# Eight attention heads taken in pairs instead of one by one, and a square root placed ahead of a weight split

**Trace summary.** The page is one execution under the profiler, slowest core; times in us unless marked ns, Lnnn a source line. Parts: engine busy times, 40 slices in busy tenths (PEclk is TensorE's granted clock), DMA queues, the critical chain, the costliest instruction groups (busy, mean ns, idle before and its releaser), DMA issues.

```text
span 1108.2 us, 12529 instructions
## 1 busy us (share of the span) xinstructions
PE 1071.2 (97%) x5130; PEld 497.9 (45%) x5130; DVE 338.0 (31%) x625; ACT 194.2 (18%) x336; POOL 37.8 (3%) x62
## 2 busy tenths in 40 slices
PE   9999999999999999999999898989898989898998
PEld 9887878633434343434343333333332424242432
DVE  5889867322212212122212121211121212031212
ACT  7676673400000000100000000000000000000000
POOL 1325000000000000000000000000000000000000
PEclk9999999999999999999999999999999999999999
DMA  9764459999999999999999999999999999999997
GB/s 358 305 216 143 133 223 425 394 429 426 437 430 428 433 430 435 428 426 429 430 433 434 431 433 431 429 434 432 432 432 428 435 433 432 432 429 432 428 423 285
DMA packets 25540, 438.66 MB, mean 396 GB/s; under 512 B 2976, under 2 KB 3232, under 8 KB 6432
## 3 DMA queue, kind: packets, MB, share of 16 engines
q1 hardware_dynamic: 24624, 431.45, 92.2%
q10 hardware_dynamic: 880, 6.69, 1.5%
HBM read 437.08 MB, written 1.05 MB: 395 GB/s over the span
## 4 chain that ended last, share of the span: by engine, by line
PE 70%; DMA 26%; ACT 1%; DVE 1%; issue 1%; SPq 1%; ACTq 0%
DMA ring<-in_expert_q 24%; PE bank L1008 22%; PE bank L1034 20%; PE bank L534 10%; PE bank L976 5%; PE bank L939 5%; PE bank L521 3%; PE bank L858 2%; PE bank L609 2%; DMA acc_r<-in_x 1%; PE bank L658 1%; DVE ring_s L1504 0%; PE bank L974 0%; ACT ring_s L1112 0%; PE bank L646 0%
## 5 line engine op out<-in xcount | busy, mean ns | idle before, releaser
L1008 PE MATMUL bank<-ring,feat_r 128*64 128x512 f32 x1536 | 346.4, 604 | 12.7 <-DMA ring<-in_expert_q 12.7
L1008 PEld LDWEIGHTS bank<-ring,feat_r 128*64 128x64 f32 x1536 | 107.9, 139 | 239.5 <-issue 217.4
L1034 PE MATMUL bank<-ring,feat_r 128*64 128x512 f32 x736 | 166.6, 596 | 5.6 <-DMA ring<-in_expert_q 5.0
L1901 DVE TENSOR_SCALAR late_r<-bank 128x512 f32<-128x512 f32 x32 | 22.1, 692 | 427.9 <-PE bank L1008 427.9
L1008 PE MATMUL bank<-pool_r,feat_r 128*64 128x512 f32 x512 | 119.6, 617 | 9.5 <-DMA pool_r<-in_expert_q 9.4
L534 PE MATMUL bank<-ring_s,feat_s 128*128 128x512 f32 (+2 forms) x396 | 121.4, 388 | 0.2 <-DVE ring_s L1504 0.2
L1448 ACT ACTIVATE late_r<-late_r 128x512 f32<-128x512 f32 x32 | 20.2, 630 | 469.1 <-DVE late_r L1901 469.1
L1034 PEld LDWEIGHTS bank<-ring,feat_r 128*64 128x64 f32 x736 | 51.6, 137 | 107.7 <-issue 101.4
L1925 DVE TENSOR_TENSOR acc_r<-bank,acc_r 128x512 f32<-128x512 f32 x64 | 44.3, 691 | 150.4 <-PE bank L976 150.4
L534 PEld LDWEIGHTS bank<-ring_s,feat_s 128*128 128x128 f32 x396 | 71.3, 188 | 13.7 <-issue 1.3
L1008 PEld LDWEIGHTS bank<-pool_r,feat_r 128*64 128x64 f32 x512 | 36.6, 141 | 85.0 <-issue 71.7
(11 more groups left out here) (229 smaller groups left out, 671.6 us busy)
## 6 DMA issues: line engine op xcount, KB each, us to landing
ring<-in_expert_q SPq DMA_DIRECT2D x58, 4096.0 KB, 26.9
pool_r<-in_expert_q SPq DMA_DIRECT2D x19, 4096.0 KB, 27.7
ring<-in_expert_q SPq DMA_DIRECT2D x16, 2048.0 KB, 13.3
ring<-in_head_w SPq DMA_DIRECT2D x23, 1024.0 KB, 5.0
ring<-in_expert_q SPq DMA_DIRECT2D x19, 1024.0 KB, 17.1
pool_r<-in_expert_q SPq DMA_DIRECT2D x7, 2048.0 KB, 15.9
pool_r<-in_expert_q SPq DMA_DIRECT2D x4, 1024.0 KB, 5.8
ring<-in_head_w SPq DMA_DIRECT2D x5, 768.0 KB, 13.2
```

Of the source, the lines that this page charges most:

```text
L1008: mm = pe.matmul(b[e * SLOTS:(e + 1) * SLOTS, :], xT[:, k, e * SLOTS:(e + 1) * SLOTS], w[:, e, g, :], start=(late and k == 0), stop=(k == ...
L1034: mm = pe.matmul(bank[4 + h][e * SLOTS:(e + 1) * SLOTS, :], aT[k // 4][:, k % 4, e * SLOTS:(e + 1) * SLOTS], w[:, q, e, :], start=(k == 0) ...
L1901: ts(glu, bank[2 * f][:], LIMIT, None, ALU.min).then_inc(sem(f"glu_ready{f}"), 1)
```

**Old kernel.**

- time, median of 3 runs: 1110.33 us (1109.77 to 1112.87)
- the profiled execution: time, span of the core: 1109.9 us, 1108.2 us
- busy: PE, DVE, ACT, POOL: 1071.2, 338.0, 194.2, 37.8 us
- read from HBM: 437.08 MB, 395 GB/s over the span
- mean granted clock of TensorE: 0.988

**Computes.**

```
q = rms_norm(q, q_norm); k = rms_norm(k, k_norm)        # 8 heads, 96 wide, rotated in the last 32
sc = einsum('bqhd,bkhd->bhqk', q, k) * scale            # causal
p = softmax(where(mask, sc, -inf)); o_a = einsum('bhqk,bkhd->bqhd', p, v)   # v 64 wide
o_b = rms_norm(o_b, subln) * (1 - lambda_init)          # of the second branch, its root is moved
merged = sigmoid(gate_a) * (o_a @ w_branch_mla) + sigmoid(gate_b) * (o_b @ w_branch_diff)
h = h + merged @ w_out;  h = h + moe_ffn(rms_norm(h, ffn_norm))
```

**Patch.** The loop over eight heads becomes a loop over four pairs, on TensorE, ScalarE and VectorE alike. The scores of a pair are computed one after the other, and so are its scalings, its exponentials, its turns and its two copies. Each of these steps is issued for the next pair before the present pair is turned. ScalarE's square root stood behind the split of weight chunk 25 and now stands ahead of the split of chunk 24; VectorE's inversion and multiplication with it stay behind the scaling of the last pair. The gates' products between the steps are the same sixteen, dealt out otherwise. No instruction is added or removed.

```diff
@@ -765,23 +765,28 @@
                 mm.then_inc(sem("qka_turned"), 1)
             for half in range(2):
                 pe.wait_ge(sem(f"qkaT_copied{half}"), 1)
-            for s in range(SUB, HEADS):
+            for s in range(SUB, HEADS, 2):
                 if s == SUB:
                     scores(s)
-                if s < HEADS - 1:
                     scores(s + 1)
-                if s == SUB:
                     for half in range(2):
                         pe.wait_ge(sem(f"qkaT_copied{half}"), HA // 2)
-                gate_part(s, 0)
+                    gate_part(s, 0)
+                if s < HEADS - 2:
+                    scores(s + 2)
+                    scores(s + 3)
                 if s > SUB:
-                    probs_turn(s - 1 - HD)
-                gate_part(s, 1, (0,) if s == HEADS - 1 else (0, 1))
-                if s > SUB and (s - SUB) % 2 == 0:
-                    pair_values((s - SUB) // 2 - 1)
-
+                    gate_part(s, 0)
+                gate_part(s, 1)
+                gate_part(s + 1, 0)
+                probs_turn(s - HD)
+                probs_turn(s + 1 - HD)
+                if s < HEADS - 2:
+                    gate_part(s + 1, 1)
+                    pair_values((s - SUB) // 2)
+
+            gate_part(HEADS - 1, 1, (0,))
             o_b_turn(0)
-            probs_turn(HD + HA - 1)
             gate_part(HEADS - 1, 1, (1,))
             o_b_turn(1)
             pair_values(HA // 2 - 1)
@@ -1327,37 +1332,37 @@
             act.dma_start(b1_sb, b1).then_inc(sem("b1_landed"), 16)
             for a, part in enumerate(b2_sb):
                 act.dma_start(part, b2[a]).then_inc(sem("b2_landed"), 16)
-            for s in range(SUB, HEADS + 1):
+            for s in range(SUB, HEADS, 2):
                 t = s - HD
-                if s >= HEADS - 1:
-                    probsT_copy(t - 1)
-                    if s == HEADS:
-                        act.wait_ge(ring_used, chunk_index("w_bd", 0, 0))
-                    gate_copy(HEADS // 4 - 1, s - HEADS + 1)
-                    oT_copy(s - HEADS + 1)
-                    continue
-                if s == SUB + 3:
-                    act.wait_ge(sem("gate_half"), 1)
-                    gate_copy(s // 4, 0)
                 if s == SUB:
                     exps(s)
-                else:
-                    probsT_copy(t - 1)
-                exps(s + 1)
-                if s == SUB + 3:
-                    act.wait_ge(ring_used, chunk_index("w_in", 4, O_GATE + s // 4 * HALF) + 1)
-                    gate_copy(s // 4, 1)
-                if s % 2 == 0:
-                    split_hi(14 + s // 2)
-                if s == SUB + 1:
+                    exps(s + 1)
+                if s < HEADS - 2:
+                    exps(s + 2)
+                    exps(s + 3)
+                if s == HEADS - 4:
+                    act.wait_ge(sem("ob_summed"), NM)
+                    act.activation(ssq[:, 40:40 + 2 * HD], ssq[:, 40:40 + 2 * HD], ACT.Sqrt, bias=eps[:],
+                                   scale=1.0 / DV).then_inc(sem("ob_norm_steps"), 1)
+                split_hi(14 + s // 2)
+                probsT_copy(t)
+                probsT_copy(t + 1)
+                if s == SUB:
                     act.wait_ge(sem("headed"), HD)
                     for m in range(NM):
                         act.activation(tok_r[:, m * WD:(m + 1) * WD], o_b[:, m].rearrange("p a b -> p (a b)"),
                                        ACT.Square).then_inc(sem("ob_squared"), 1)
-                if s == SUB + 6:
-                    act.wait_ge(sem("ob_summed"), NM)
-                    act.activation(ssq[:, 40:40 + 2 * HD], ssq[:, 40:40 + 2 * HD], ACT.Sqrt, bias=eps[:],
-                                   scale=1.0 / DV).then_inc(sem("ob_norm_steps"), 1)
+                if s == SUB + 2:
+                    act.wait_ge(sem("gate_half"), 1)
+                    gate_copy(2, 0)
+                    act.wait_ge(ring_used, chunk_index("w_in", 4, O_GATE + 2 * HALF) + 1)
+                    gate_copy(2, 1)
+                if s == HEADS - 2:
+                    oT_copy(0)
+                    gate_copy(HEADS // 4 - 1, 0)
+                    oT_copy(1)
+                    act.wait_ge(ring_used, chunk_index("w_bd", 0, 0))
+                    gate_copy(HEADS // 4 - 1, 1)
 
             act.wait_ge(sem("scores"), SUB + HA)
             load_expert_chunk(act, NHEAD + ONCE[1], ONCE[1] % JOB_CHUNKS, ONCE[1] // JOB_CHUNKS)
@@ -1715,33 +1720,33 @@
                 stt(featT[1][:, 0:4, c], v3(bank[m][:], 4), sub_gain, featT[0][:, 0:4, c], ALU.mult, ALU.subtract)\
                     .then_inc(sem("featT_ready"), 1)
 
-            for s in range(SUB, SUB + HA + 1):
+            for s in range(SUB, SUB + HA, 2):
                 if s == SUB:
-                    scale_mask(s)
-                if s < SUB + HA - 1:
-                    scale_mask(s + 1)
-                if s == SUB + HA - 1:
-                    dve.wait_ge(sem("ob_norm_steps"), 1)
-                    link(dve.reciprocal(rstd[:, 40:48], ssq[:, 40:48]))
-                    ob_scale(0)
-                    ob_scale(1)
-                if s == SUB + HA:
-                    oT_lo(0)
-                if s > SUB:
-                    split_lo(14 + (s - 1) // 2, ((s - 1) % 2,))
-                if s == SUB + HA:
-                    oT_lo(1)
-                if s == SUB:
-                    probs_scale(s)
-                if s < SUB + HA - 1:
-                    probs_scale(s + 1)
+                    for h in range(2):
+                        scale_mask(s + h)
+                    for h in range(2):
+                        probs_scale(s + h)
+                if s < SUB + HA - 2:
+                    for h in range(2, 4):
+                        scale_mask(s + h)
+                    for h in range(2, 4):
+                        probs_scale(s + h)
                 if s == SUB + 2:
                     for m in range(NM):
                         dve.wait_ge(sem("ob_squared"), m + 1)
                         dve.tensor_reduce(ssq[:, 40 + HD * m:40 + HD * (m + 1)], v3(tok_r[:, m * WD:(m + 1) * WD], HD),
                                           AX.X, ALU.add).then_inc(sem("ob_summed"), 1)
-                if s > SUB and (s - SUB) % 2 == 0:
+                if s > SUB:
                     pair_out((s - SUB) // 2 - 1)
+                if s == SUB + HA - 2:
+                    dve.wait_ge(sem("ob_norm_steps"), 1)
+                    link(dve.reciprocal(rstd[:, 40:48], ssq[:, 40:48]))
+                    ob_scale(0)
+                    ob_scale(1)
+                split_lo(14 + s // 2)
+            oT_lo(0)
+            oT_lo(1)
+            pair_out(HA // 2 - 1)
             split_lo(22)
 
             def gate(name, h, g0, b0):
```

**Effect.** Run time stayed within half a per cent, up by 0.2%.

The median of 15 runs is 1113.08 us (1110.82 to 1117.36), that of the kernel before 1110.38 (1109.28 to 1112.87): a ratio of 1.002, with a 95% interval from 1.0013 to 1.0028, which is 1.4 to 3.1 us. That is inside the range and nearer to the upper end than the forecast of 1111.9; the interval holds the sum of +1.6. The profiled execution took 1111.8 us with a span of 1110.0, against 1109.9 and 1108.2.

The account below looks back on a forecast made before the run. The prediction took the expert weight stream, started behind TensorE's fourth values, to bound the kernel. Terms -1.0 + 1.9 + 0.7 = +1.6 us took the profiled 1109.9 to 1111.5; with 0.4 for the median, 1111.9 us, range 1109.0 to 1114.2.

Parts of the forecast that it names:

- What sets the end: Expert weight stream, started behind TensorE's fourth values; moving that product moves the end one for one.
- The hole of 1.02: TensorE's idle time ahead of the other branch's first turn; the earlier root closes it, -1.0 us.
- The first wait: TensorE ahead of the first pair's values, waiting for ScalarE's split and two copies, +1.9 us.
- The third: TensorE's wait ahead of the third pair's values, made late by the root on ScalarE, +0.7 us.
- The second pair: Second pair's values: ScalarE's copies are 0.9 us ahead of TensorE, so no wait.
- The work of TensorE stays: TensorE's gate products, scores, turns and values on the head's chain keep their durations; no change in time.
- side by side in itself gives nothing: Two heads' scores side by side on TensorE take 1.31 us, twice 0.66, so no gain.
- The clock rival: TensorE's clock falls in the wait at the first pair's values, 1.7 us more, 1113.6 us; chance 0.16.
- the point that decides is between 1.97 and 2.62: Idle time on TensorE, in us, beyond which its clock falls, read from seven waits among the experts.
- both rows agree that it depends on how long: Expert rows taken to show that the length of TensorE's idle time decides whether its clock falls.
- The upper bound: First wait 2.6 if VectorE takes up head 11 later, third 1.4 for the same reason: +3.0 us.
- The table load: ScalarE ahead of the third pair's values: by the skill page's added drain, wait 2.1, sum +3.0 us.

Follow-up runs that it names:

- a busy delay of 1.80: Kernel before plus eight unread 128x512 matmuls on TensorE ahead of the first pair's values, no wait and no other order; 1112.12 us, ratio 1.0014.
- the root alone: Kernel before with only the square root and its table load moved ahead of the same pair's split, no pairing; 1109.09 us, ratio 0.9986.
- the third of the four executions taken last: Changed kernel with nothing further changed, one of four single profiled executions; 1113.22 us, without a fall of TensorE's clock.

**Why the prediction was right, and where it was off.**

- **What sets the end** was right: the first expert transfer follows the fourth values (155.09 and 155.13 in the earlier trace rows, 156.3 and 156.37 after), and a busy delay of 1.80 moved the median by 1.9 (0.4 to 2.7).
- **The hole of 1.02** closed, as its term says; the root alone gives it (-1.11 in delay, -1.0 in the median).
- **The first wait**, term +1.9, measured 1.86 with the copies behind the split as its releaser. **The third**, term +0.7, measured 0.80; without the root there it is gone. The second pair has none.
- **"The work of TensorE stays"** and "side by side in itself gives nothing" were off by a little: the terms as measured make -1.02 + 1.86 + 0.80 = 1.64, the transfer moved by 1.35. TensorE's own rows between are 0.3 shorter. In the kernel before, two values with no wait between them start 8.53 apart:

```profile
139.14 0.87 PE L695 MATMUL bank<-late_r,pool_r 128*64 128x256 f32 x8
...
147.67 0.87 PE L695 MATMUL bank<-late_r,pool_r 128*64 128x256 f32 x8
```

In the changed kernel the same work takes 8.45 (129.63 to 138.08, in the result's rows): two turns, and two heads' scores, side by side save 0.08 a pair, which over the four pairs is of the size of the 0.3.

- **The clock rival** was right in place and price (1.7 foretold from the earlier trace rows, 1.62 measured) and wrong in the step "the point that decides is between 1.97 and 2.62". That took seven waits of one length in one trace for a rule, and "both rows agree that it depends on how long" doesn't hold up: in the trace of the root alone none of the five waits of 2.62 or 2.63 us among the experts has slowed products behind it. The wait of 1.86 let the clock fall in three of seven executions, so forecast and rival are both true, each in part of the runs; with three in seven the mean is 1.35 + 0.7 = 2.05, inside the interval of 1.4 to 3.1. The chance of 0.16 was too low. The falls account for about half of the gap between the trace's +1.35 and the medians' +2.7; the other half isn't shown to have a cause. The point forecast, 1111.9, lies 1.2 under the median: its sum was 0.3 too high, and it had no falls in it. The range held because it was drawn to take this rival in.
- **The upper bound** was added up a little high: 1.9 with half of 1.22 is 2.5, not 2.6, and 0.7 with the same is 1.3, so it comes to +2.8 and not +3.0. The range doesn't rest on it.
- **The table load.** The Trainium skill, "ScalarE: Activation LUTs", section "What ACT_TABLE_LOAD costs", has a drain beside the load, and the prediction's estimate from it made the third wait 2.1. The trace differs: load at 143.19, root at 144.49, split at 144.70, wait 0.80; the measurement decides.

What stays open: the time from the first expert transfer to the start of TensorE's last group of products differs between single executions by up to 2.8 us (944.9 in the root alone, 947.6 in the third of the four executions taken last), in kernels with and without a wait. I found no cause. It is as large as the effects looked for, and it is part of the spread of the runs.

**What to carry to other kernels.**

Side by side in one engine's order gains only what switching costs, here 0.08 us a pair. What pairing did besides was to lengthen the first pair's way round over the other engines, so before pairing add up that way for each pair and hold it against the first engine's work. Where a wait has a string of steps behind it, taking one step away can move it to the next place (1.86 to 1.46 here); check what the step's own follower releases. And a wait of two microseconds on TensorE may cost nearly as much again in its clock, in some runs only (1.62 for 1.86 here): take several profiles before you let one stand for the kernel.

**What the runs showed of the hardware that was not expected.**

The same wait, 1.84 to 1.88 us, was followed by PEclk at 1.00 in four executions and by a fall to the lower level, worth 1.62 us, in three. The Trainium skill, "TensorE: Matmul & The Clock Gate", Part 1, calls the number of slow matmuls at a kernel's start run-variable; here the fall itself is. The experts of the changed kernel, in the first trace, show that the length of a wait doesn't decide it there either, one way or the other:

```profile
623.02 5.35 PE L1039 MATMUL bank<-ring,feat_r 128*64 128x512 f32 x16 [1.98 <-DMA ring<-in_expert_q]
...
963.04 3.65 PE L1013 MATMUL bank<-pool_r,feat_r 128*64 128x512 f32 x16 [2.61 <-DMA pool_r<-in_expert_q]
```

Behind 1.98 us the sixteen products took 5.35 (PEclk 0.59 between 624 and 626 us), behind 2.61 they took 3.65 (PEclk 1.00 between 962 and 968); in the kernel before it was the other way round. And eight matmuls for nothing, in place of the wait, made the kernel 1.5 us faster in the median.
